# Six landing and six hi buffers, five split convolution chunks, and one tap sum, the norm's squares and the softmax scaling on TensorE

## The chip, the cores and the metric

The kernel runs on all eight cores of one Trainium2 chip, each with its own engines and its own DMA queue, and no core waits for another. The metric is the device time of the slowest core, in microseconds.

## The reference

Two layers of a streaming encoder over 512 tokens of width 1024, in float32. Every layer takes one RMSNorm of the residual through one input projection, runs a token mixer beside a cross-attention with four heads into 256 memory tokens, and adds the output projection of both; a SwiGLU feed-forward follows. Layer 0 mixes by a gated linear recurrence, layer 1 by a convolution module. What the change touches is layer 1:

```
u = a * sigmoid(gate)                       # both from the input projection, 2 x 1024 columns
y = depthwise_conv31(u) + dw_b              # causal, 31 taps for each of 1024 channels
yn = (y - mean(y)) * rsqrt(var(y) + EPS) * ln_g + ln_b
mixer = silu(yn)
s = q k^T * 128**-0.5; p = softmax(s); x_out = p v      # 4 heads of 128, 256 memory tokens
x = x + concat(mixer, x_out) @ w_out
```

## The kernel before

**Tiling.** Each core computes 64 tokens of the output. In layer 0 it works on 128 rows (its own tokens and the 64 before), and the memory's keys and values are computed by every core. All weights are therefore read by every core: 114 chunks of [128, 2048] float32, 1 MB each, one after the other in the order of `USES`: i, q, fz, xq0, kv0, g, keys1a, out0, keys1b, gu0 (22 chunks), down0 (11), vals1a, conv (6), conv3 (2), xq1 (2), vals1b, out1 (6), gu1 (22), down1 (11). conv[0] to conv[5] and conv3[0], conv3[1] are the convolution module's input projection, two chunks for each of its four pieces of 256 channels (`CONV`).

**Splits.** TensorE multiplies float32 exactly in one of two ways. A *whole* chunk goes in as float32 (`whole_rows`, `attended`). A *split* chunk is cut in two fp32r parts: ScalarE copies its high part into one of `HI` = 4 buffers wH (`hi`), VectorE writes the rest over the landed chunk itself (`lo`), and `exact` then does three matmuls for one product, wH by activation high and low, and wL by activation high. `WHOLE` and `SPLIT` list which is which, and `PLACE` gives a split chunk's number. `hi(n)` waits for the landing, and for TensorE to be done with the split chunk that had its buffer, `HI` places earlier. Both engines have their whole program written out in order; `ahead(n)` splits the chunk `AHEAD` = 3 places after n.

**Landing buffers.** SP issues each chunk's DMA (`fetch`) into a slot. There are `RAW` = 8 slots of their own and ten more that lie over tensors which are not in use at the time. `SLOT` is worked out ahead, `BEFORE[n]` is the chunk that had the slot, and the fetch waits for its `chunk_done`. A chunk listed in `ADDED` takes one of the ten for the first time, and `fetch` adds the wait that makes its tensor free (`AT_...`). SP is one queue in program order: what stands behind a waiting fetch waits too. The bias rows of layer 1 are fetched ahead of gu0[4], once out0[1] is done.

**From down0 to the convolution.** TensorE runs down0's eleven chunks, then the first half of vals1a. VectorE adds the result to the residual (`renew(6)`), TensorE turns it (`turn(MIX1)`) between the halves of vals1a, VectorE multiplies by the norm's gain (`norm_gain`), and ScalarE and VectorE make its high and low parts hn1H and hn1L. Then come the chunks of conv. For each piece VectorE adds the bias (`unit_rows`), ScalarE takes the sigmoid, VectorE multiplies (`unit`), TensorE turns (`unit_turn`) and ScalarE copies (`unit_copy`). There are eight tiles of 128 channels, r = 0 to 7. The 31 products of a tile are made by VectorE (r = 0, 2, 6), by ScalarE in 31 small instructions (r = 1, 3, 4) or by GpSimd (r = 5, 7), and VectorE sums them (`tap_sum`).

**The layer norm's tail.** After the scores and the last value rows TensorE turns half of x (`own_turn(1)`), takes the channel mean of y in three steps (`channel_mean`), turns the normalised softmax, turns the other half of x, does the attention, and takes the mean of the squares, which VectorE has summed over the eight tiles (ypart). Two matmuls of 256 columns with no use of their own (`KEEP_UP`) stand between. Then `attended` multiplies the attention's rows by out1[0] and out1[1], and `mixed` does the other four chunks of out1 once the norm's result is there.

## Time and profile before

| | us |
|---|---|
| median of three timed runs | 499.8 |
| the three runs | 499.8, 480.6, 500.18 |
| profiled execution | 483.33 |
| its span, core 1 (slowest) | 481.8 |
| the other seven cores' spans | 477.4 to 479.3 |
| TensorE busy | 464.7 |
| VectorE busy | 368.9 |
| ScalarE busy | 319.6 |

The profile is of one execution, on its slowest core. Times in its rows are microseconds from the span's start; busy time leaves out register, semaphore and DMA-issuing instructions. The page's chain of waits follows the last instruction back through what released it; here 78% of it are TensorE's instructions. A float32 matmul shows as two records of TensorE, an fp32r one and a turning as one.

### The profile page before, as it was taken

What the parts mean: (1) busy time and instruction counts of PE and PEld (TensorE: products, weight loads), DVE (VectorE), ACT (ScalarE), POOL (GpSimd) and SP (SyncE); (2) the same over time, 40 slices, a digit from 0 to 9 for tenths busy, and PEclk for the clock granted to TensorE, in tenths of its full rate; (3) what the DMA queues carried; (4) which work ended last, traced back from release to release, by engine and by line L of the source; (5) the groups of instructions that cost most, each with busy time, mean ns of one, the idle gap of its engine ahead of it and who ended that gap; (6) DMA issues with size and microseconds to landing.
All of it is one profiled execution on the core that took longest, in us unless ns stands there. A gap on an engine that the chain in (4) does not pass through costs nothing.

```text
span 481.8 us, 6880 instructions; the slowest of 8 cores (477.4 to 481.8 us)
## 1 busy us (share of the span) xinstructions
PE 464.7 (96%) x2274; PEld 367.9 (76%) x2274; DVE 368.9 (77%) x370; ACT 319.6 (66%) x416; POOL 22.9 (5%) x36
## 2 busy tenths in 40 slices
PE   6899999999999999999999999999999999999994
PEld 6388888888899899988788888876458557877772
DVE  2479875755585687877899998766787977999983
ACT  3636358632434447838987777756997878998952
POOL 0004500000000000000000000000240000000001
PEclk9899999999999999999999999999999999999998
DMA  7999169520079852489999999999999999999911
GB/s 211 320 325 326 56 187 313 199 88 0 1 234 307 333 176 87 176 263 324 347 326 333 345 335 343 338 341 337 339 333 336 333 345 335 333 338 344 353 51 22
DMA packets 17827, 125.68 MB, mean 261 GB/s; under 512 B 1976, under 2 KB 2112, under 8 KB 2944
## 3 DMA queue, kind: packets, MB, share of 16 engines
q1 hardware_dynamic: 17792, 125.24, 78.0%
q8 instruction: 19, 0.31, 0.3%
q14 instruction: 16, 0.13, 0.1%
HBM read 124.97 MB, written 0.26 MB: 260 GB/s over the span
## 4 chain that ended last, share of the span: by engine, by line
PE 78%; issue 7%; ACT 7%; DVE 4%; DMA 3%; SPq 0%; DVEq 0%; ACTq 0%
PE ps L1340 17%; PE ps L1342 16%; PE ps L1341 16%; PE ps L1674 6%; ACT wH L547 4%; DMA raw<-weights 3%; PE ps L1346 3%; PE ps L1513 3%; PE ps L1347 2%; PE ps L1769 2%; PE ps L1360 1%; PE ps L1411 1%; PE ps L1469 1%; PE ps L1415 1%; PE ps L1421 1%
## 5 line engine op out<-in xcount | busy, mean ns | idle before, releaser
L907 DVE TENSOR_TENSOR wL<-raw,wH 128x2048 fp32r<-128x2048 f32 x68 | 154.9, 2291 | 16.2 <-ACT wH L547 10.6
L547 ACT ACTIVATE wH<-raw 128x2048 fp32r<-128x2048 f32 x68 | 129.7, 1917 | 19.7 <-PE ps L1342 12.0
L907 DVE TENSOR_TENSOR lo_more<-raw_more,wH 128x2048 fp32r<-128x2048 f32 x34 | 77.7, 2291 | 7.0 <-ACT wH L547 6.9
L547 ACT ACTIVATE wH<-raw_more 128x2048 fp32r<-128x2048 f32 x34 | 64.8, 1914 | 3.7 <-PE ps L1342 2.4
L1340 PE MATMUL ps<-wH,hfH 128*128 128x512 f32 x88 | 35.4, 402 | 0.3 <-DVE lo_more L907 0.3
L1346 PE MATMUL ps<-wH,hf 128*128 128x512 f32 x84 | 34.4, 409 | 1.0 <-DVE hf L939 0.3
L1341 PE MATMUL ps<-wH,hfL 128*128 128x512 f32 x88 | 34.4, 391 | 0.0
L1340 PE MATMUL ps<-wH,hnH 128*128 128x512 f32 x72 | 28.9, 401 | 0.1
L1341 PE MATMUL ps<-wH,hnL 128*128 128x512 f32 x72 | 28.0, 389 | 0.0
L1340 PE MATMUL ps<-hnH,wH 128*128 128x512 f32 x64 | 25.6, 400 | 0.0
L1342 PE MATMUL ps<-hnL,wH 128*128 128x512 f32 x64 | 25.0, 391 | 0.0
L1341 PE MATMUL ps<-hnH,wL 128*128 128x512 f32 x64 | 24.9, 389 | 0.0
L1674 PE MATMUL ps<-raw,hn 128*128 128x512 f32 x56 | 24.9, 592 | 0.0
L662 ACT ACTIVATE sig<-ps,cst_sb 128x512 f32<-128x512 f32 x8 | 5.5, 691 | 25.5 <-PE ps L1342 25.5
L1342 PE MATMUL ps<-wL,hfH 128*128 128x512 f32 x56 | 21.9, 391 | 0.0
L1342 PE MATMUL ps<-wL,hnH 128*128 128x512 f32 x56 | 21.8, 390 | 0.0
L1346 PEld LDWEIGHTS ps<-wH,hf 128*128 128x128 f32 x84 | 15.8, 188 | 7.0 <-issue 4.2
L1340 PEld LDWEIGHTS ps<-wH,hfH 128*128 128x128 f32 x88 | 16.5, 188 | 4.4 <-issue 1.3
L1674 PEld LDWEIGHTS ps<-raw,hn 128*128 128x128 f32 x56 | 10.4, 190 | 11.6 <-issue 11.5
L1341 PEld LDWEIGHTS ps<-wH,hfL 128*128 128x128 f32 x88 | 16.6, 188 | 3.1
L1347 PE MATMUL ps<-lo_more,hf 128*128 128x512 f32 x48 | 18.8, 392 | 0.0
L1340 PE MATMUL ps<-memH,wH 128*128 128x256 f32 x64 | 18.3, 286 | 0.0
(307 smaller groups left out, 1023.5 us busy)
## 6 DMA issues: line engine op xcount, KB each, us to landing
raw<-weights SPq DMA_DIRECT2D x78, 1024.0 KB, 16.6
raw_more<-weights SPq DMA_DIRECT2D x36, 1024.0 KB, 16.9
bias_rows<-rows SPq DMA_DIRECT2D x2, 1024.0 KB, 15.0
xrow<-xw SPq DMA_DIRECT2D x3, 512.0 KB, 14.7
mrow<-mem SPq DMA_DIRECT2D x1, 1024.0 KB, 25.9
x<-xw SPq DMA_DIRECT2D x1, 512.0 KB, 4.8
out<-res SPq DMA_DIRECT2D x1, 256.0 KB, 3.0
cst_sb<-cst SPq DMA_DIRECT2D x1, 182.5 KB, 5.9
```

Source lines behind the costliest of these rows:

```text
L547: A(wH[:, i % HI, :], raw_slots[SLOT[n]], ACT.Copy).then_inc(hi_ready, 1)
L662: A(sig[:, h % 2, :], ps[:, h % 2, :], ACT.Sigmoid, bias=c1("fz", h)).then_inc(z_sig, 1)
L907: V.tensor_tensor(lo_slots[SLOT[n]], raw_slots[SLOT[n]], wH[:, i % HI, :].bitcast(F32), ALU.subtract).then_inc(lo_ready, 1)
L1340: mm(to, a[0], b[0], start=start, stop=False)
L1341: mm(to, a[1], b[0], start=False, stop=False)
L1342: return mm(to, a[0], b[1], start=False, stop=stop)
L1346: mm(to, a, b[0], start=start, stop=False)
L1347: return mm(to, a, b[1], start=False, stop=stop)
L1360: ins = nc.tensor.transpose(ps[:, 6 + g % 2, k * P:(k + 1) * P], scaled(u)[:, (4 * half + k) * P:(4 * half + k + 1) * P], ident[:, :])
L1513: ins = mm(ps[:, 6 + lv % 2, h * OWN:(h + 1) * OWN].rearrange("p (n l) -> p n l", l=L), kb[:, h, :], later, start=True, stop=True)
L1674: ins = mm(ps[:, bank, :], hn1[:, k, :], whole(n, kk), start=(k == 0), stop=(k == KT - 1))
L1769: ins = mm(ps[:, 6 + b, :], xo1[:, 2 * c + kk, :], whole(n, 2 * kk + b), start=(c == 0 and kk == 0), stop=False)
```

## The change

Three things are changed together.

1. **Buffers.** `RAW` is 6 and `HI` is 6; the bytes are the same. So there are 16 landing slots in all, for 18, and a fetch that follows a slot's release comes two chunks earlier in the order of releases. The `AT_...` points move forward by two.
2. **Splits.** conv[0] to conv[4] are split; before, these were conv[1] and conv[2]. The chunks to be split during down0 are listed in `DOWN_SPLITS`: one for each step and one more at the steps 4, 6 and 8, so that the list runs up to conv[2]. conv[3] takes conv[1]'s place in the program, conv[4] that of conv[2].
3. **The tail.** Tile 7's taps are summed by TensorE with 31 matmuls of GpSimd's products by the identity; the bias is added on the way out. The squares are taken in two halves, and TensorE sums them over the tiles in eight matmuls. The softmax is scaled in its turning: a matmul with the diagonal matrix of the reciprocals (spread_rcp) takes the place of ScalarE's four scalings and the eight turnings. `own_turn(1)` moves behind the mean, and the two matmuls of `KEEP_UP` go.

```diff
@@ -65,10 +65,10 @@
 for _name, _n, _at in USES:
     FIRST[_name] = len(STORE)
     STORE += range(_at, _at + _n)
-RAW, HI = 8, 4
-
-
-WHOLE = [FIRST["conv"]] + list(range(FIRST["conv"] + 3, FIRST["xq1"] + 2)) + [FIRST["out1"], FIRST["out1"] + 1, FIRST["gu1"] + 1, FIRST["down1"] + 3]
+RAW, HI = 6, 6
+
+
+WHOLE = list(range(FIRST["conv"] + 5, FIRST["xq1"] + 2)) + [FIRST["out1"], FIRST["out1"] + 1, FIRST["gu1"] + 1, FIRST["down1"] + 3]
 SPLIT = [n for n in range(NCH) if n not in WHOLE]
 PLACE = {n: i for i, n in enumerate(SPLIT)}
 
...
-AT_OUT = FIRST["gu0"] + 3
-AT_REST = FIRST["gu0"] + 9
+AT_OUT = FIRST["gu0"] + 1
+AT_REST = FIRST["gu0"] + 7
 ROWS_END = FIRST["conv"] + 2
-AT_ROW0 = FIRST["conv"] + 21
...
@@ -109,9 +109,12 @@
 BEFORE = [max([m for m in range(n) if SLOT[m] == SLOT[n]], default=None) for n in range(NCH)]
 HELD = [sum(SLOT[m] == SLOT[n] for m in range(n + 1)) for n in range(NCH)]
 AHEAD = 3
+
+FURTHER = (4, 6, 8)
+DOWN_SPLITS = [[SPLIT[PLACE[FIRST["down0"]] + AHEAD + i] for i in range(c + sum(e < c for e in FURTHER), c + 1 + sum(e <= c for e in FURTHER))]
+               for c in range(NB - 2)]
 WARM_UP = 11
 KEEP_WARM = 7
-KEEP_UP = 2
 
 
 COL, NCOL = {}, 0
...
         mix1 = place("mix1", [P, KT, P], F32R, at=at_mix)
...
+        tap_total = ps[:, 1, 4 * OWN:5 * OWN]
 
         def v_at(t):
 
...
@@ -439,7 +445,7 @@
                     sp.wait_ge(c_sum, SUMMED[4])
                 if n == AT_ROW1:
 
-                    sp.wait_ge(c_sum, SUMMED[7])
+                    sp.wait_ge(c_total, 1)
                 if n == AT_KEY:
 
                     sp.wait_ge(xo_acc, 2)
...
@@ -737,19 +743,20 @@
                 if j:
                     hidden_hi(j - 1)
             for c in range(NB - 2):
-                ahead(FIRST["down0"] + c)
+                for n in DOWN_SPLITS[c]:
+                    hi(n)
                 if c == 2:
                     hidden_hi(NB - 1)
 
             table_for(ACT.Sqrt)
-            hi(FIRST["conv"] + 1)
+            hi(FIRST["conv"] + 3)
             square(MIX1)
             for half in range(2):
                 ks = slice(4 * half, 4 * half + 4)
                 act.wait_ge(n_gain, 2 * MIX1 + half + 1)
                 A(hn1H[:, ks, :], hn1[:, ks, :], ACT.Copy).then_inc(unit_hi, 1)
             root(MIX1)
-            hi(FIRST["conv"] + 2)
+            hi(FIRST["conv"] + 4)
             hi(FIRST["vals1b"])
 
             def unit_copy(j):
...
@@ -797,15 +804,13 @@
             table_for(ACT.Exp)
             hi(FIRST["out1"] + 2)
             softmax_exp(1, OWN)
-            act.wait_ge(s_rcp, 1)
-            for h in range(XH):
-                ins = A(prob1[0:OWN, h, :], prob1[0:OWN, h, :], ACT.Copy, scale=small[0:OWN, ERCP + h:ERCP + h + 1])
-            ins.then_inc(s_norm, 1)
             values_copy(FIRST["vals1b"])
             act.wait_ge(pt_tr, 2)
             A(probT1[:, :, :, :], ps[:, 0, :], ACT.Copy).then_inc(pt_copy, 1)
             act.wait_ge(ln_cent, 1)
-            A(ysq[:, :, :], y[:, :, :], ACT.Square).then_inc(ln_sq, 1)
+            for half in range(2):
+                ks = slice(4 * half, 4 * half + 4)
+                A(ysq[:, ks, :], y[:, ks, :], ACT.Square).then_inc(ln_sq, 1)
             table_for(ACT.Sqrt)
             act.wait_ge(xo_blank, 1)
             act.wait_ge(xo_acc, 2)
...
@@ -1160,19 +1165,20 @@
                 if j:
                     hidden_lo(j - 1)
             for c in range(NB - 2):
-                ahead(FIRST["down0"] + c)
+                for n in DOWN_SPLITS[c]:
+                    lo(n)
                 if c == 2:
                     hidden_lo(NB - 1)
             dve.wait_ge(chunk_done, FIRST["vals1a"])
             renew(6)
-            lo(FIRST["conv"] + 1)
+            lo(FIRST["conv"] + 3)
             norm_gain(MIX1)
             mean(MIX1)
             for half in range(2):
                 ks = slice(4 * half, 4 * half + 4)
                 dve.wait_ge(unit_hi, half + 1)
                 V.tensor_tensor(hn1L[:, ks, :], hn1[:, ks, :], hn1H[:, ks, :].bitcast(F32), ALU.subtract).then_inc(unit_lo, 1)
-            lo(FIRST["conv"] + 2)
+            lo(FIRST["conv"] + 4)
             lo(FIRST["vals1b"])
 
             dve.wait_ge(in_rows1, 16)
...
@@ -1234,17 +1240,18 @@
             tap_sum(6, rows_act[:, 0, :, :], (c_prod_dve, 3))
             add_bias(6, 7)
             dve.wait_ge(s_exp, 2 * XH)
-            V.reciprocal(small[0:OWN, ERCP:ERCP + XH], small[0:OWN, ESUM:ESUM + XH]).then_inc(s_rcp, 1)
-            tap_sum(7, rows_act[:, 1, :, :], (c_prod_pool, 2))
-            add_bias(7, 8)
+            link(V.reciprocal(small[0:OWN, ERCP:ERCP + XH], small[0:OWN, ESUM:ESUM + XH]))
+            V.tensor_tensor(spread_rcp[0:OWN, :, :], ident[0:OWN, 0:OWN].unsqueeze(1).broadcast_to([OWN, XH, OWN]),
+                            small[0:OWN, ERCP:ERCP + XH].unsqueeze(2).broadcast_to([OWN, XH, OWN]), ALU.mult).then_inc(s_norm, 1)
+            dve.wait_ge(c_total, 1)
+            V.tensor_tensor(y[:, 7, :], tap_total, cst[:, COL["dwb"] + 7:COL["dwb"] + 8].broadcast_to([P, OWN]), ALU.add).then_inc(c_done, 1)
 
             columns_of = lambda name: cst[:, COL[name]:COL[name] + KT].unsqueeze(2).broadcast_to([P, KT, OWN])
             wide = lambda t: t.unsqueeze(1).broadcast_to([P, KT, OWN])
             dve.wait_ge(ln_sum, 1)
             V.tensor_tensor(y[:, :, :], y[:, :, :], wide(ps[:, 4, 0:OWN]), ALU.subtract).then_inc(ln_cent, 1)
 
-            dve.wait_ge(ln_sq, 1)
-            V.reduce_sum(ypart[:, :], ysq[:, :, :].rearrange("p k t -> p t k"), AX_X).then_inc(ln_part, 1)
+            dve.wait_ge(ln_sq, 2)
             V.tensor_tensor(y[:, :, :], y[:, :, :], columns_of("lng"), ALU.mult).then_inc(ln_scaled, 1)
             dve.wait_ge(ln_var, 1)
             link(V.tensor_scalar(yrstd[:, :], ps[:, 4, OWN:P], EPS, None, ALU.add))
...
@@ -1684,13 +1691,13 @@
                     ins = exact(ps[:, bank, :], (hn1H[:, k, :], hn1L[:, k, :]), part(n, kk), k == 0, k == KT - 1)
                 ins.then_inc(chunk_done, 1)
 
-            whole_rows(CONV[0], 0, 0)
+            split_rows(CONV[0], 0, 0)
             split_rows(CONV[0] + 1, 1, 0)
             split_rows(CONV[1], 0, 1)
             unit_turn(0)
-            whole_rows(CONV[1] + 1, 1, 1)
+            split_rows(CONV[1] + 1, 1, 1)
             pe.wait_ge(c_glu, 1)
-            whole_rows(CONV[2], 0, 0)
+            split_rows(CONV[2], 0, 0)
             unit_turn(1)
             whole_rows(CONV[2] + 1, 1, 0)
             pe.wait_ge(c_glu, 2)
...
@@ -1707,7 +1714,13 @@
             ins.then_inc(xq_tr, 1)
             values(FIRST["vals1b"], 1, 1, 2)
             scores(1, xqT1, OWN)
-            values(FIRST["vals1b"], 1, 2, 4)
+            values(FIRST["vals1b"], 1, 2, 3)
+            pe.wait_ge(c_prod_pool, 2)
+            pe.wait_ge(c_ub, 4)
+            for t in range(TAPS):
+                ins = mm(tap_total, ident[:, :], rows_act[:, 1, :, t], start=(t == 0), stop=(t == TAPS - 1))
+            ins.then_inc(c_total, 1)
+            values(FIRST["vals1b"], 1, 3, 4)
 
             def half_width(n, c, bank, a):
 
...
@@ -1769,21 +1782,18 @@
                         ins = mm(ps[:, 6 + b, :], xo1[:, 2 * c + kk, :], whole(n, 2 * kk + b), start=(c == 0 and kk == 0), stop=False)
                 ins.then_inc(chunk_done, 1)
 
-            pe.wait_ge(c_ub, 4)
-            own_turn(1)
             for i, (first, last) in enumerate(MEAN_STEPS):
                 pe.wait_ge(c_done, i + 1)
                 ins = channel_mean(4, y, first, last)
                 if i == 0:
-                    for j in range(KEEP_UP):
-                        mm(ps[:, 1, 0:256], ident[:, :], x[:, 0:256], start=True, stop=True)
                     pe.wait_ge(s_norm, 2)
                     for t in range(MT):
                         for h in range(XH):
                             at = (t * XH + h) * OWN
-                            turned_prob = nc.tensor.transpose(ps[:, 0, at:at + OWN], prob1[0:OWN, h, t * P:(t + 1) * P], ident[0:OWN, 0:OWN])
+                            turned_prob = mm(ps[:, 0, at:at + OWN], prob1[0:OWN, h, t * P:(t + 1) * P], spread_rcp[0:OWN, h, :], start=True, stop=True)
                     turned_prob.then_inc(pt_tr, 1)
             ins.then_inc(ln_sum, 1)
+            own_turn(1)
             pe.wait_ge(kv_v, 2)
             own_turn(0)
             pe.wait_ge(pt_copy, 2)
@@ -1792,8 +1802,11 @@
                     ins = mm(ps[:, 1, h * OWN:(h + 1) * OWN], vals[:, t, h * P:(h + 1) * P], probT1[:, t, h, :],
                              start=(t == 0), stop=(t == MT - 1))
             ins.then_inc(xo_acc, 1)
-            pe.wait_ge(ln_part, 1)
-            mm(ps[:, 4, OWN:P], sm(INV_D).broadcast_to([P, P]), ypart[:, :], start=True, stop=True).then_inc(ln_var, 1)
+            for r in range(KT):
+                if r % 4 == 0:
+                    pe.wait_ge(ln_sq, r // 4 + 1)
+                ins = mm(ps[:, 4, OWN:P], sm(INV_D).broadcast_to([P, P]), ysq[:, r, :], start=(r == 0), stop=(r == KT - 1))
+            ins.then_inc(ln_var, 1)
             pe.wait_ge(xo_hi, 2)
             attended(0)
             attended(1)
```

VectorE at the end of down0, before. In these rows wL and lo_more written from raw and wH are the lo parts of split chunks, actL is down0's activation, and x is the residual sum that opens layer 1.

```order
L1149 TENSOR_TENSOR actL<-ps,actH 128x256 [waits act_hi0]
L907 TENSOR_TENSOR wL<-raw,wH 128x2048 [waits hi_ready] x5
L907 TENSOR_TENSOR lo_more_122<-raw_more_121,wH 128x2048 [waits hi_ready]
L1136 TENSOR_TENSOR x<-ps,x 128x512 [waits chunk_done]
L1136 TENSOR_TENSOR x<-ps,x 128x512
L907 TENSOR_TENSOR wL<-raw,wH 128x2048 [waits hi_ready]
L932 TENSOR_TENSOR hn_94<-ps,cst_sb 128x512 [waits n_tr] x2
```

The same place now.

```order
L1154 TENSOR_TENSOR actL<-ps,actH 128x256 [waits act_hi0]
L912 TENSOR_TENSOR wL<-raw,wH 128x2048 [waits hi_ready]
L912 TENSOR_TENSOR lo_more_111<-raw_more_110,wH 128x2048 [waits hi_ready]
L912 TENSOR_TENSOR lo_more_113<-raw_more_112,wH 128x2048 [waits hi_ready]
L912 TENSOR_TENSOR lo_more_115<-raw_more_114,wH 128x2048 [waits hi_ready]
L912 TENSOR_TENSOR wL<-raw,wH 128x2048 [waits hi_ready] x4
L912 TENSOR_TENSOR lo_more_121<-raw_more_120,wH 128x2048 [waits hi_ready]
L1141 TENSOR_TENSOR x<-ps,x 128x512 [waits chunk_done]
L1141 TENSOR_TENSOR x<-ps,x 128x512
L912 TENSOR_TENSOR wL<-raw,wH 128x2048 [waits hi_ready]
```

Six splits stood between actL and the residual sum, now there are nine: those of conv[0], conv[1] and conv[2] have come ahead of it. ScalarE's order is the same, with the table load for the square root behind the ninth.

TensorE in the layer norm's tail, before: from the last value rows (memH) to the attended chunks (xo).

```order
L1342 MATMUL ps<-wL,memH 128x512
L1745 MATMUL ps<-ident,x 128x64 x4
L1750 MATMUL ps<-y,small 128x64 x6
L1779 MATMUL ps<-x,ident 128x256 x2
L1784 MATMUL ps<-ident,prob_129 128x64 x8
L1750 MATMUL ps<-y,small 128x64 x2
L1745 MATMUL ps<-ident,x 128x64 x4
L1792 MATMUL ps<-probT_130,vals 128x64 x8
L1796 MATMUL ps<-ypart,small 128x64
L1769 MATMUL ps<-raw,xo_133 128x512 x8
```

The same stretch now, from the taps (rows_act) on; the last six matmuls of the value rows stand between the taps and the mean.

```order
L1721 MATMUL ps<-rows_act,ident 128x64 x31
L1347 MATMUL ps<-wH,memH 128x512
L1348 MATMUL ps<-wH,memL 128x512
L1349 MATMUL ps<-wL,memH 128x512
...
L1763 MATMUL ps<-y,small 128x64 x6
L1793 MATMUL ps<-spread_rcp,prob_128 128x64 x8
L1763 MATMUL ps<-y,small 128x64 x2
L1758 MATMUL ps<-ident,x 128x64 x8
L1802 MATMUL ps<-probT_129,vals 128x64 x8
L1808 MATMUL ps<-ysq,small 128x64 x8
L1782 MATMUL ps<-raw,xo_133 128x512 x8
```

The 31 tap matmuls are new, and the mean of y now comes at once behind the value rows, with both halves of x turned behind it. The mean of the squares is eight matmuls for one.


## Rows read from the trace of the kernel before

**Rows 1.** The page, its first lines.
```profile
span 481.8 us, 6880 instructions; the slowest of 8 cores (477.4 to 481.8 us)
PE 464.7 (96%) x2274; PEld 367.9 (76%) x2274; DVE 368.9 (77%) x370; ACT 319.6 (66%) x416; POOL 22.9 (5%) x36
```

**Rows 2.** The cores: span and mean granted clock.
```profile
core 1: 481.8 us, clock 0.989
...
die 0 (median of its cores): 478.1 us, clock 0.995
```

**Rows 3.** Stretches of core 1: busy us (count) of each engine, PEclk, DMA, GB/s.
```profile
201.00:206.00 5.00, 5.00 (x23) 4.13 (x23) 4.76 (x4) 3.85 (x2) 0.00 (x0) 1.00 0.00 0
300.00:330.00 30.00, 30.00 (x131) 23.58 (x130) 22.02 (x18) 18.87 (x17) 0.31 (x1) 1.00 1.00 339
372.00:446.00 74.00, 71.54 (x322) 52.58 (x323) 67.19 (x68) 64.07 (x65) 0.00 (x0) 0.98 1.00 338
```

**Rows 4.** The timeline of SP's queue: the bias rows' issue.
```profile
203.80 0.33 SPq L468 DMA_DIRECT2D bias_rows<-rows  x1
```

**Rows 5.** SP's issue line at 191.5 to 192.8 us, and landing.
```profile
L446 SPq DMA_DIRECT2D raw_more<-weights x2: 327/336/344, 191.6 to 192.1; - x2
...
DMA to landing us min/median/max: 6.0/7.6/9.2
```

**Rows 6.** The same at 305 to 306 us: conv[2].
```profile
L446 SPq DMA_DIRECT2D raw<-weights x1: 328/328/328, 305.2 to 305.2; - x1
...
DMA to landing us min/median/max: 13.0/13.0/13.0
```

**Rows 7.** The timeline of VectorE: start, us taken, instruction, idle before.
```profile
316.08 1.29 DVE L1136 TENSOR_TENSOR x<-ps,x 128x512 f32<-128x512 f32 x2 [3.86 <-PE ps L1342]
317.29 2.28 DVE L907 TENSOR_TENSOR wL<-raw,wH 128x2048 fp32r<-128x2048 f32 x1
319.48 1.28 DVE L932 TENSOR_TENSOR hn<-ps,cst_sb 128x512 f32<-128x512 f32 x2
...
321.03 0.69 DVE L1174 TENSOR_TENSOR hn1L<-hn,hn1H 128x512 fp32r<-128x512 f32 x1
```

**Rows 8.** The timeline of ScalarE, the same columns.
```profile
309.85 1.28 ACT L604 ACT_TABLE_LOAD   x1
...
312.20 1.92 ACT L547 ACTIVATE wH<-raw 128x2048 fp32r<-128x2048 f32 x1 [0.86 <-DMA raw<-weights]
```

**Rows 9.** The chain of waits in order of time: start, us, what.
```profile
322.33 3.43 PE ps L1674 x8
...
364.16 0.84 PE ps L1745 x8
365.00 1.34 PE ps L1750 x12
366.34 0.92 PE ps L1779 x4
...
367.33 0.69 PE ps L1784 x8
```

**Rows 10.** The timeline of TensorE: two matmuls, twelve apart, of split conv[1].
```profile
326.30 0.39 PE L1340 MATMUL ps<-wH,hn1H 128*128 128x512 f32 x1
...
329.02 0.39 PE L1340 MATMUL ps<-wH,hn1H 128*128 128x512 f32 x1
```

**Rows 11.** Groups of ScalarE at 331 to 360 us: busy, mean ns, idle before.
```profile
L769 ACT ACTIVATE rows_act<-ub,cst_sb 128x64 f32<-128x64 f32 x62 | 15.7, 399 | 0.1
```

**Rows 12.** The timeline of TensorE: the attended chunks.
```profile
372.16 8.80 PE L1769 MATMUL ps<-raw,xo 128*128 128x512 f32 x16 [0.35 <-ACT xo L812]
```

**Rows 13.** A stretch of TensorE: busy, granted clock, DMA share, GB/s.
```profile
372.00:376.00 4.00, 3.84 (x5) 0.57 1.00 334
```

**Rows 14.** The timelines of ScalarE and VectorE at 461 to 466 us.
```profile
462.27 1.92 ACT L547 ACTIVATE wH<-raw 128x2048 fp32r<-128x2048 f32 x1 [4.56 <-PE ps L1347]
...
464.29 2.29 DVE L907 TENSOR_TENSOR wL<-raw,wH 128x2048 fp32r<-128x2048 f32 x1 [1.92 <-ACT wH L547]
```

More of the change, by code:

```diff
@@ L80 @@
 AT_STATE = FIRST["g"] + 1
-AT_OUT = FIRST["gu0"] + 3
-AT_REST = FIRST["gu0"] + 9
+AT_OUT = FIRST["gu0"] + 1
+AT_REST = FIRST["gu0"] + 7
 ROWS_END = FIRST["conv"] + 2
-AT_ROW0 = FIRST["conv"] + 21
-AT_BIAS = FIRST["conv"] + 17
-AT_MEM = FIRST["conv"] + 23
-AT_ROW2 = FIRST["conv"] + 20
-AT_ROW1 = FIRST["conv"] + 22
-AT_KEY = FIRST["conv"] + 26
+AT_ROW0 = FIRST["conv"] + 19
+AT_BIAS = FIRST["conv"] + 15
+AT_MEM = FIRST["conv"] + 21
+AT_ROW2 = FIRST["conv"] + 18
+AT_ROW1 = FIRST["conv"] + 20
+AT_KEY = FIRST["conv"] + 24
 ADDED = {AT_VALUE: VALUE_SLOT, AT_STATE: MIX_SLOT, AT_STATE + 1: ROW_SLOTS[0], AT_STATE + 2: ROW_SLOTS[1], AT_OUT: ROW_SLOTS[2],
@@ L263, in build @@
         halves = place("halves", [P, 2, BLK], at=at_f)
+        spread_rcp = place("spread_rcp", [P, XH, OWN], at=at_f + 2 * KB)
         mix1 = place("mix1", [P, KT, P], F32R, at=at_mix)
@@ L302, in build @@
             "glu", "sig", "u", "tr", "ub", "prod_pool", "prod_dve", "prod_act", "sum", "done"))
-        ln_sum, ln_cent, ln_sq, ln_part, ln_scaled, ln_var, ln_ms, ln_root, ln_norm, ln_silu, ln_hi, ln_lo = (sem("ln_" + n) for n in (
-            "sum", "cent", "sq", "part", "scaled", "var", "ms", "root", "norm", "silu", "hi", "lo"))
+        ln_sum, ln_cent, ln_sq, ln_scaled, ln_var, ln_ms, ln_root, ln_norm, ln_silu, ln_hi, ln_lo = (sem("ln_" + n) for n in (
+            "sum", "cent", "sq", "scaled", "var", "ms", "root", "norm", "silu", "hi", "lo"))
         r_out, r_out_dve, r_fold, r_gu, r_gu_fold, r_root, r_root_copy = (sem(n) for n in (
@@ L308, in build @@
         dw_turned = sem("dw_turned")
+        c_total = sem("c_total")
         fin_spread, fin_copied = sem("fin_spread"), sem("fin_copied")
```

3 lines of the change are left out of this document (1 added, 2 removed).

## The prediction

> **What bounds the kernel now.** I read the page first, then the cores, the stretches, the timelines of the two places that the diff touches, and the chain of waits. The profiled execution took 483.33 us, a span of 481.8 us on core 1 and 1.5 us around it [rows 1]; TensorE is busy 96% of it. Of the three timed runs one is at 480.6 us and two are at about 500 us, so the median of 499.8 us lies 16.5 us above the execution that I argue from. My sum, and the number that I predict, is for an execution like the profiled one. Core 1 is 3.7 us over its die's median [rows 2]; part of that is the clock, see below.
>
> Three limits take turns. From about 206 us the DMA queue never rests: 339 GB/s at 300 to 330 us and 338 GB/s at 372 to 446 us, a share of 1.00 [rows 3]. One chunk is 1.05 MB, so it takes 1.05/0.339 = 3.1 us. Before that the queue had rested: nothing moved at 201 to 206 us [rows 3], since the bias rows were only issued at 203.80 us [rows 4]. From about 393 us VectorE is the limit, busy 67.2 of the 74 us at 372 to 446 us [rows 3]. In between TensorE runs without a gap, and in the layer norm the chain runs through its small matmuls.
>
> **Part 1: six landing buffers for eight.** Each weight chunk is now issued when an older one is done, two places later. While the queue is saturated that costs nothing, since the landing order and rate stay. It costs at the restart at 204 us: gu0[2] and gu0[3], which were through before the pause, now wait for out0[0] and out0[1]. The bias rows wait for out0[1] too, so it was done at 203.7 us, and out0[0] one split chunk (2.7 us) earlier, at 201.0 us. A chunk issued to an empty queue lands 6.0 us later [rows 5], so data flows 6.0 - 3.1 = 2.9 us after the issue. So the queue restarts at 203.9 instead of 206.7 us, 2.8 us sooner, with 2 x 3.1 = 6.2 us more to move: every later chunk lands 3.4 us later. I take 3; the bounds are 0 and 6.2.
>
> **Part 2: the splits at the end of down0.** conv[2] was issued at 305.17 us and landed 13.0 us later, at 318.2 us [rows 6]. Before, ScalarE split it only after the norm's copies. Now its two splits stand ahead of the residual sum that opens the layer, on both engines. That sum started at 316.08 us [rows 7]. That a split waits for its chunk there is visible already: at 312.20 us ScalarE waited 0.86 us for the DMA [rows 8]. Step by step, with the shift of 3: conv[2] lands at 321.2; hi 1.92 us to 323.1; lo 2.29 us to 325.5; the sum, 1.29 us, to 326.8. Behind it stands conv[3]'s lo. Its hi follows the table load (1.28 us plus 0.2) and runs from 324.7 to 326.6, its lo from 326.8 to 329.1. Then the gain (1.28 us) to 330.4, two small ones of 0.3 us and the first half of hn1L (0.69 us) to 331.4 [rows 7, 8]. conv[0], now split, needs that half; before it started at 322.33 us [rows 9]. **+9.1 us.** Without the shift it is +6.1 us; with the shift at 6.2 us it is +12.3 us. SP also waits for what TensorE does late, but nothing that it fetches then is used before 345 us.
>
> **Part 3: three more chunks split.** A whole chunk is eight records in 3.43 us [rows 9]; a split chunk is twelve matmuls, 329.02 - 326.30 = 2.72 us [rows 10]. Three chunks are 3 x 0.71 = 2.1 us of TensorE. Only conv[0]'s 0.7 us lies ahead of the first unit that ScalarE's taps wait for. After that ScalarE's 93 taps stand nearly without idle time (0.1 us before them [rows 11]), and the query rows are copied behind them, so they hold what follows. I take **-0.7 us** (bounds 0 and -2.1).
>
> **Part 4: the layer norm's tail.** Small f32 matmuls of 64 columns go at 0.84/8 = 0.105 us a record, or 1.34/12 = 0.112, and a matmul has two records [rows 9]. Added to TensorE: the taps, 31 x 2 x 0.105 = 6.5 us; the softmax turning as matmuls, 16 x 0.105 - 0.69 = 1.0 us; the squares, 14 more records x 0.112 = 1.6 us. Removed: the two keep-up matmuls, 0.92 us [rows 9], and about 0.9 us of waits in that stretch. DVE's tap sum of 2.2 us, its sum of squares and ScalarE's four scalings vanish, but they ran beside TensorE. Sum: **+7.3 us** at the start of attended(0). If the freed waits were all of the chain there, it would be +3; that is my lower bound.
>
> **Part 5: behind it.** The 16 records of the attended chunks took 8.80 us [rows 12], against 2 x 3.43 = 6.9 us at full clock, since the granted clock was 0.57 at 372 to 376 us [rows 13]. The new order keeps TensorE busy up to there, but then DVE's splits hold the mixed chunks. **-1.5 us.** Such a fall costs 1.9 us where it comes, and the new idle spell of 8 us ahead of the turning at 326 us may bring one: 0 to +1.9, taken at 0. In gu1 DVE is the limit and all stays shifted. At the end ScalarE waited 4.56 us for a hi buffer (TensorE's chunk_done) and DVE behind it 1.92 us [rows 14]; with six hi buffers that wait goes: **-1.9 us.** What is late next there is the last chunk, but it has over 4 us.
>
> Sum: 9.1 - 0.7 + 7.3 - 1.5 - 1.9 = +12.3 us, 483.3 + 12.3 = **495.6 us**, 2.6% slower.
>
> The taps read their moving operand with a step of 31 elements, 124 bytes; the rows above are of dense operands. The Trainium skill (SBUF — State Buffer, "Door 1: The DMA port swizzle") says that reads are fast only while they stay in a 16-byte line, so a step of up to four f32 is free and a longer one pays. No row of this trace has such a step, so it is a rival below.
>
> **Rivals.**
> - *Strided taps cost twice.* Then 6.5 us more stand on TensorE between the scores and the last value rows: 502 us. Against: the weight loads beside the records may hide it.
> - *No wait at conv.* If conv[2] were there in time, parts 3 to 5 remain: 483.3 - 2.1 + 7.3 - 1.5 - 1.9 = 485 us. It would need a landing some 8 us sooner (the sum opens at 316.08, two splits take 4.3 us); rows 3 and 6 speak against it.
> - *The tail hides its matmuls.* Part 2 stays and part 4 is 0: 488 us.
> - *Faster.* The tail is DVE's: the tap sum (2.2 us), the sum of squares (1.0 us) and the scaling (1.7 us, ScalarE) were what was waited for. Place: the stretch from 364 to 372 us. Price: -4.9 us, with -2.1, -1.9 and -1.5 it gives 473 us. It decides where conv[2] lands before 312 us and the taps fit into a pause of TensorE. The chain shows TensorE and no pause [rows 9], so this is unlikely.
>
> **How the numbers follow.** Forecast 0.68, strided taps 0.12, no wait at conv 0.10, tail hidden 0.06, faster 0.04. 2% is 9.7 us, about what a measurement of this kernel tells from no change: the border is 493.0 us. The forecast's own range is 490 to 500 us (shift at 0: -3; a clock fall: +1.9, ACT's taps not holding: -1.4), and some 0.1 of its chance lies under 493. So slower 0.70, within 2% 0.26, faster 0.04. The range takes in the no-wait case and the strided one: 485 to 503.
>
> **What would show it.** Part 2: DVE's residual sum starts at about 325 us, with idle time ahead of the lo before it put down to ScalarE or the DMA; conv[0] starts near 331 us. Part 4: 62 records of the taps take 6.5 us, and attended(0) starts some 16 us later than 372 us. Part 5: no wait of ScalarE for TensorE before the last hi's. Part 1: gu0[4] lands at about 217 us. It is wrong if the residual sum starts before 320 us, or if the layer norm's sum is not behind the last value rows.

## The result, and the profile after

The changed kernel took 502.9 and 503.8 us, the kernel before 480.6 and 481.4 us: **a ratio of 1.047, 95% interval 1.041 to 1.052, slower.** The medians shown with the result, 511.5 and 490.6 us, each take in slower executions too, in which cores of a die run at 0.81 of the clock for a long stretch (159 to 162 us in the traces below); these are left out below, except where both sides of a ratio have them. Against the profiled execution of before (483.33 us) the profiled one of after is 19.6 us longer; 12.3 were forecast.

The page of after, core 7, and the cores; they answer to [rows 1, 2].

```profile
span 501.2 us, 7079 instructions; the slowest of 8 cores (492.5 to 501.2 us)
PE 477.8 (95%) x2366; PEld 385.8 (77%) x2366; DVE 371.9 (74%) x372; ACT 321.0 (64%) x416; POOL 22.8 (5%) x36
...
PEclk9999999999999999999999999899997899999998
```
```profile
core 0: 500.4 us, clock 0.977
...
core 2: 492.5 us, clock 0.990
...
core 4: 500.1 us, clock 0.972
...
core 7: 501.2 us, clock 0.974
```

Two things are to be seen. PEclk has two dents, in slices 26 and 31 to 32, where [rows 3] stood at 1.00 and 0.98. And three cores, 0, 4 and 7, stand at 500 to 501 us, the other five at 492.5 to 494.5 us.

Where the time came from is read best over all eight cores, from the signals that the trace records when a chunk's last matmul is done (medians of the eight cores, us; the last chunk's signal comes about 1 us behind the end of the span; the forecast is that of the prediction's own parts):

| until | before | after | added since the line above | forecast |
|---|---|---|---|---|
| conv[0] done | 323.3 | 332.4 | +9.1 | +8.4 (9.1 - 0.7) |
| xq1[1] done | 353.6 | 361.4 | -1.3 | 0 |
| vals1b done | 361.6 | 376.8 | +7.4 | +6.5 |
| out1[0], the first attended chunk, done | 373.3 | 389.4 | +0.9 | +0.8 and -1.5 |
| end | 479.0 | 495.4 | +0.3 | -1.9 |
| slowest core's end | 482.7 | 502.1 | +3.0 over the median | 0 |

*The residual sum.* Three timelines of core 2, ScalarE, VectorE, TensorE (start, us taken, instruction, idle before), which answer to [rows 7, 8]:

```profile
317.26 1.91 ACT L553 ACTIVATE wH<-raw_more 128x2048 fp32r<-128x2048 f32 x1 [3.92 <-DMA raw_more<-weights]
319.19 1.28 ACT L610 ACT_TABLE_LOAD   x1
```
```profile
319.27 2.29 DVE L912 TENSOR_TENSOR lo_more<-raw_more,wH 128x2048 fp32r<-128x2048 f32 x1 [3.54 <-ACT wH L553]
321.48 1.28 DVE L1141 TENSOR_TENSOR x<-ps,x 128x512 f32<-128x512 f32 x2
322.70 2.29 DVE L912 TENSOR_TENSOR wL<-raw,wH 128x2048 fp32r<-128x2048 f32 x1
324.91 1.28 DVE L937 TENSOR_TENSOR hn<-ps,cst_sb 128x512 f32<-128x512 f32 x2
```
```profile
315.49 0.39 PE L1349 MATMUL ps<-wL,memH 128*128 128x512 f32 x1
322.42 1.94 PE L1367 MATMUL ps<-ident,x 128*128 128x128 f32 x8 [6.54 <-DVE x L1141]
324.01 0.78 PE L1347 MATMUL ps<-wH,memH 128*128 128x512 f32 x1
324.59 0.63 PE L1348 MATMUL ps<-wH,memL 128*128 128x512 f32 x1
```

ScalarE waits 3.92 us for conv[2] to land, VectorE 3.54 us for its hi, and TensorE idles 6.54 us until the residual sum is there. This is the chain that was forecast, link by link; over the eight cores the sum starts at 321.5 to 323.8 us, where "about 325" was forecast.

*The clock.* Stretches of core 2, then of core 0: busy us of PE, PEld, DVE, ACT and POOL, PEclk, DMA share, GB/s.

```profile
316.00:320.00 4.00, 0.00 (x0) 0.00 (x0) 0.73 (x1) 2.72 (x2) 0.00 (x0) 0.85 1.01 342
320.00:324.00 4.00, 1.58 (x8) 1.61 (x9) 4.00 (x4) 3.73 (x5) 0.00 (x0) 0.50 0.48 176
...
380.00:384.00 4.00, 4.00 (x38) 4.00 (x37) 0.69 (x1) 2.14 (x4) 0.00 (x0) 1.00 1.02 344
```
```profile
376.00:380.00 4.00, 4.00 (x32) 3.77 (x31) 0.03 (x1) 1.02 (x1) 0.00 (x0) 1.00 0.63 190
380.00:384.00 4.00, 4.00 (x27) 3.93 (x26) 1.38 (x2) 2.80 (x5) 0.00 (x0) 0.69 0.99 293
384.00:388.00 4.00, 4.00 (x20) 4.00 (x20) 0.00 (x0) 0.38 (x1) 0.00 (x0) 0.50 1.02 283
```

There are two falls to half (1.2 for 2.4 GHz) that matter. One begins on every core at 318 to 321 us, in TensorE's idle spell, and lasts 6.8 or 10.2 us. The other begins at 380 to 383 us on cores 0, 4 and 7 alone and lasts 10.2 or 13.7 us, and TensorE did not idle before it on any of the three (core 0: 4.00 of 4 us). From vals1b's end to out1[0]'s end these three take 17.6 to 19.2 us and the other five 12.6 or 12.7. These 4.9 to 6.6 us are nearly the whole difference between the two groups of cores. Core 7, the slowest, was also 1.1 us behind the median at conv[0], and its clock fell once more, at 474.7 us for 3.4 us.

Groups of small matmuls (busy us, mean ns), core 2 and core 0:

```profile
L1721 PE MATMUL ps<-rows_act,ident 128*128 128x64 f32 x62 | 7.5, 297 | 0.0
L1793 PE MATMUL ps<-spread_rcp,prob 64*128 64x64 f32 x16 | 2.0, 275 | 0.0
L1808 PE MATMUL ps<-ysq,small 128*128 128x64 f32 x16 | 1.9, 275 | 0.0
```
```profile
L1808 PE MATMUL ps<-ysq,small 128*128 128x64 f32 x16 | 3.6, 421 | 0.0
```

The taps' 62 records take 7.5 us, not 6.5; the same sixteen records of the squares take 1.9 us on core 2 and 3.6 on core 0, at half clock.

### The profile page after: what moved, and what is told of

The parts are those of the page before. It is cut to its first block, busy times and chain, and to the rows that moved or that the text cites. A ratio compares the mean times of both kernels' runs of the same rounds, so it can differ in the third digit from the quotient of the medians.

```text
span 501.2 us, 7079 instructions; the slowest of 8 cores (492.5 to 501.2 us)
## 1 busy us (share of the span) xinstructions
PE 477.8 (95%) x2366; PEld 385.8 (77%) x2366; DVE 371.9 (74%) x372; ACT 321.0 (64%) x416; POOL 22.8 (5%) x36
## 4 chain that ended last, share of the span: by engine, by line
PE 81%; ACT 6%; DMA 5%; issue 3%; DVE 3%; ACTq 0%; DVEq 0%; SPq 0%
PE ps L1347 15%; PE ps L1349 15%; PE ps L1348 15%; PE ps L1353 5%; PE ps L1354 4%; ACT wH L553 4%; DMA raw_more<-weights 4%; PE ps L1681 3%; PE ps L1520 2%; PE ps L1782 2%; PE ps L1367 2%; PE ps L1407 1%; PE ps L1721 1%; DVE lo_more L912 1%; PE ps L1418 1%
## 5 line engine op out<-in xcount | busy, mean ns | idle before, releaser
L912 DVE TENSOR_TENSOR wL<-raw,wH 128x2048 fp32r<-128x2048 f32 x63 | 143.3, 2288 | 18.7 <-ACT wH L553 17.7
L553 ACT ACTIVATE wH<-raw 128x2048 fp32r<-128x2048 f32 x63 | 119.4, 1912 | 14.5 <-DMA raw<-weights 14.3
L912 DVE TENSOR_TENSOR lo_more<-raw_more,wH 128x2048 fp32r<-128x2048 f32 x42 | 95.3, 2284 | 10.0 <-ACT wH L553 9.9
L553 ACT ACTIVATE wH<-raw_more 128x2048 fp32r<-128x2048 f32 x42 | 79.8, 1915 | 9.8 <-DMA raw_more<-weights 5.7
L1354 PE MATMUL ps<-lo_more,hf 128*128 128x512 f32 x52 | 20.4, 392 | 0.0
L1349 PE MATMUL ps<-wL,hfH 128*128 128x512 f32 x48 | 18.8, 392 | 0.0
L1349 PE MATMUL ps<-memL,wH 128*128 128x256 f32 x64 | 18.1, 283 | 0.0
L1347 PE MATMUL ps<-wH,actH 128*128 128x512 f32 x44 | 17.3, 393 | 0.0
## 6 DMA issues: line engine op xcount, KB each, us to landing
raw<-weights SPq DMA_DIRECT2D x70, 1024.0 KB, 12.3
xrow<-xw SPq DMA_DIRECT2D x3, 512.0 KB, 14.4
```

What stands on the lines that cost most here:

```text
L553: A(wH[:, i % HI, :], raw_slots[SLOT[n]], ACT.Copy).then_inc(hi_ready, 1)
L912: V.tensor_tensor(lo_slots[SLOT[n]], raw_slots[SLOT[n]], wH[:, i % HI, :].bitcast(F32), ALU.subtract).then_inc(lo_ready, 1)
L1347: mm(to, a[0], b[0], start=start, stop=False)
L1349: return mm(to, a[0], b[1], start=False, stop=stop)
L1354: return mm(to, a, b[1], start=False, stop=stop)
```

## Experiments

**1. The parts apart.** Four kernels, on one chip, on which the kernel before took 481.0 to 481.6 us.

*Buffers alone:*
```
-RAW, HI = 8, 4
+RAW, HI = 6, 6
```
with the helper transfers moved as in the change.

> The kernel before with six hi and six raw buffers alone (and the moved helper transfers that go with them); no further split chunk, no change in the tail. Theory A (the ring's restart is absorbed): gu0[4] lands some 3 us later than before but nothing that TensorE waits for does, conv[0] starts at 322 +- 1 as before, and the last third of the second feed-forward gets back the 1.9 us that it lost in waits for a hi buffer: 478 to 480 us against the kernel before's 481. Theory B (my forecast's part 1): all landings after 204 us stay 3 us late, conv[2] lands at about 320 and the convolution's rows end 2 to 3 us later: 482 to 484 us. The spell of the clock at half level after 318 us that all cores of the changed kernel show should be absent in A, as TensorE's idle time before the convolution is that of the kernel before.

Measured: ratio 1.002 (1.000 to 1.004), so the time lies between the two theories. gu0[4] lands at 215.1 (median of the cores) against 211.6, conv[2] at 318.1 against 316.4, conv[0] is done at 322.9 against 323.3: theory A up to there. But the end came 1.0 us later (480.0 against 479.0, medians of the cores), not 1.9 sooner. The timeline of ScalarE at the end, core 0, which answers to [rows 14]:

```profile
461.50 1.92 ACT L547 ACTIVATE wH<-raw_more 128x2048 fp32r<-128x2048 f32 x1 [1.14 <-DMA raw_more<-weights]
463.97 1.92 ACT L547 ACTIVATE wH<-raw_more 128x2048 fp32r<-128x2048 f32 x1 [0.55 <-DMA raw_more<-weights]
```

The wait for a hi buffer is gone, and in its place stands one for the landing. Two raw buffers fewer cost the stream its lead: on this core gu1[8] is issued at 373.2 and not at 366.5 us, and down1[10] lands at 463.8 and not at 458.1 (medians of the cores: 463.8 and 461.3; core 0 was the earliest of before). The old wait had not been on the path either: in the kernel before, TensorE ends down1[9] on core 2 at 467.43 us, and the last lo is ready at 467.43 too.

*Buffers and splits, the tail of before.*

> The changed kernel with the layer norm's tail of before (tile 7's taps summed by VectorE, squares by VectorE, softmax scaled by ScalarE); the buffers and the five split chunks stay. Theory A (two independent losses): the wait for conv[2]'s lo ahead of the residual sum costs 7.3 us at conv[0], the three further splits give 2.1 back, the end gives 2: about 484 to 486 us, every core with a fall of the clock at 318 to 321 us, and none in 375 to 395 us, so that the eight cores lie within 3 us of each other. Theory B (the falls of the clock in the tail come from the idle spell at 320 us and not from the tail's own matmuls): three cores still fall after 375 us and the slowest core lies some 7 us above the others.

Measured: 489.5 and 489.9 us, ratio 1.018 (1.015 to 1.021). On the four cores that never ran at 0.81 conv[0] is done at 332.5 (+9.2), xq1[1] at 361.5, so conv[0] to xq1[1] takes 29.0 us for 30.4: two splits at 0.7 each, conv[0]'s own lies before it. All eight cores fell at the idle spell, these four at 319 to 323 us, and none fell in the tail: theory A, but 4 us later than it said, as I had taken its 7.3 us from core 2, the best of eight.

*The tail alone:*

> The kernel before with the changed layer norm's tail alone: tile 7's taps and the squares summed by TensorE, softmax scaled in its turning; buffers and splits as before. Theory A (the tail's own work and a fall of the clock that its small matmuls bring): output rows of the second mixer start 8 us later on a core that keeps its clock, 488 us, and on some cores the clock falls for 7 to 14 us between 370 and 390 us, which puts the slowest core at 492 to 497 us. Theory B (a fall of the clock needs the idle spell ahead of the convolution too): no core falls in the tail, 487 to 489 us.

Measured: 496.0 us. Seven of eight cores fell at 371 to 376 us, for 13.7 us each; from vals1b to out1[0] they take 19.2 us and the eighth, core 1, 12.6. The idle spell ahead of the convolution is not needed for the fall: theory A.

*Splits without the early conv[2]:* four chunks, and on both engines
```
-            hi(FIRST["conv"] + 3)
             square(MIX1)
...
             root(MIX1)
-            hi(FIRST["conv"] + 4)
+            hi(FIRST["conv"] + 2)
+            hi(FIRST["conv"] + 3)
```

> As the run without the changed tail, but conv[2]'s hi and lo stand behind the units' hi and lo, not ahead of the residual sum, and four chunks are split instead of five (conv[4] whole). Theory A (the wait for conv[2] in front of the residual sum is the whole loss at the convolution): conv[0] starts at 322 to 323 us as before, no core falls at 318 us, the two further splits give about 1.4 us back and the end 2: 477 to 479 us. Theory B (ScalarE's taps bind the convolution, splits give little): conv[0] at 322 and 480 to 482 us.

Measured: 484.6 us, above both theories. No core fell at 318 us, and conv[0] is done at 324.0 (median), 8.5 us sooner than with conv[2] in front. So the early split is the loss. The gain did not come, though: conv[0] to xq1[1] takes 31.2 us, more than the 30.4 of before. VectorE and TensorE on core 2:

```profile
322.93 4.49 DVE L912 TENSOR_TENSOR wL<-raw,wH 128x2048 fp32r<-128x2048 f32 x2
327.34 0.74 DVE L1191 SCALAR_TENSOR_TENSOR glu<-ps,small,bias_rows 128x512 f32<-128x512 f32 x1
```
```profile
329.32 0.41 PE L1666 MATMUL ps<-ident,urow 128*128 128x128 f32 x2 [1.21 <-DVE urow L1198]
```

A third lo now stands between the units' lo and the first unit's rows, and TensorE waits 1.21 us for them. A late split loads VectorE where the first unit needs it. With conv[3] split as well and nothing waited for, the stretch should have taken 29.7 us; the wait is most of the 1.5 us that are missing. Three cores also had a fall of 3.4 us in the tail.

**2. Which part of the tail brings the clock down.** On the next chip the kernel before ran at 480.0 to 481.2 us.

*Taps alone* (squares, scaling and the two wide matmuls of KEEP_UP as before, the latter into bank 0):

> The kernel before with tile 7's taps summed by TensorE and nothing else of the change; the squares, the softmax's scaling and the two wide matmuls that keep TensorE up (now into bank 0) stay. In the run with the tail alone the last value chunk of vals1b was done 7.0 us later than before. Theory A (a long stretch of 64-column matmuls brings the clock down, whichever they are): +7.3 us of taps, less the 0.5 us that TensorE idles there in the kernel before, on a core that keeps its clock: 486 us; falls of 6.8 to 13.7 us between 370 and 385 us on most cores, slowest core 489 to 493 us. Theory B (the fall needs the squares and the turning by matmul behind the taps as well, or the missing wide matmuls): no fall longer than the 3.4 us of the kernel before, 486 to 488 us.

*The tail alone with eight wide matmuls* (four behind the taps, four behind the mean's first step):
```
+                    for j in range(4):
+                        mm(ps[:, 0, 0:256], ident[:, :], x[:, 0:256], start=True, stop=True)
                     pe.wait_ge(s_norm, 2)
```

> The run with the tail alone, and in it eight matmuls of 256 columns into a bank that nothing reads (four behind the taps, four behind the first step of the mean). They cost TensorE 8 x 0.42 = 3.4 us if it waits for nothing there. Theory A (the clock falls because the stretch holds only narrow matmuls; seven of eight cores fell for 13.7 us, which cost each 6.6 us): no core falls, or for 3.4 us at most; a core that kept its clock ends 3.4 us later (491 to 492), the slowest core comes out at 491 to 493 us, no later than the 494 to 496 us of the tail alone. Theory B (the fall has nothing to do with the width): seven cores fall again and the slowest lies at 497 to 500 us.

*The tail without the taps* (VectorE sums them as before):

> The kernel before with the changed tail except for the taps: squares summed by TensorE and softmax scaled in its turning, own_turn(1) behind the mean, no wide matmuls; tile 7's taps are summed by VectorE as before. Theory A (length of the narrow stretch): it is some 1.3 us longer than in the kernel before, out1[0] is done 12 to 14 us after vals1b against 11.6, falls stay at 3.4 us on a few cores: 481 to 484 us. Theory B (the missing wide matmuls bring the fall, the taps only the 7.3 us): most cores fall by 6.8 us or more and the slowest comes to 486 us or more.

*The tail alone, products laid down by tap:*
```
-                ins = mm(tap_total, ident[:, :], rows_act[:, 1, :, t], ...
+                ins = mm(tap_total, ident[:, :], by_tap[:, t, :], ...
```

> The run with the tail alone, but GpSimd lays tile 7's products down by tap, so that TensorE reads 64 adjacent values for each tap and not 64 values 124 bytes apart. Theory A (the stride costs TensorE some 12%): the 62 records take 6.5 us in place of 7.5 and everything behind comes about 1 us earlier; GpSimd's product may take longer but ends well ahead of the taps. Theory B (the 0.117 us of a record is the price of any such matmul in this place): 7.3 to 7.5 us as with the stride. Theory C (GpSimd's strided write is much slower and the taps wait for it): an idle spell of TensorE ahead of the taps.

*The changed kernel with KEEP_UP's two matmuls, the kernel before without them:*

> The changed kernel with one thing put back: the two matmuls of 256 columns that the change took out from behind the first step of the mean (here into bank 0). They cost TensorE 2 x 2 x 0.19 to 0.26 = 0.8 to 1.0 us. Theory A (the clock falls because the change replaced wide matmuls by narrow ones in a stretch that had hardly any wide ones): cores that kept their clock end 0.9 us later (495 to 496), no core falls for longer than 3.4 us in the tail, the slowest core is at 495 to 498 us against 502.9 of the changed kernel. Theory B (the fall comes from the added narrow matmuls and two wide ones do not matter, eight did): some cores fall for 10 to 14 us as before, slowest 501 to 504 us.

> The kernel before without its two wide matmuls behind the first step of the mean, nothing else. Theory A (they alone hold the clock there): most cores fall for 6.8 to 13.7 us after 365 us, slowest core 485 to 488 us. Theory B (their removal matters only together with the added squares and the turning by matmul): falls as in the kernel before, 3.4 us on two cores, time 480 to 481.5 us, or 0.9 us less where no core falls.

*The tail without the taps, with two wide ones behind the mean's first step, and then two more ahead of the squares:*

> The run with the changed tail except for the taps, and with the two matmuls of 256 columns put back behind the first step of the mean. Without them all eight cores fell for 10 to 14 us. Theory A (the two wide ones hold the clock as long as the stretch is not much longer than in the kernel before): no core falls for more than 3.4 us, out1[0] is done 13 to 14 us after vals1b, slowest core 481 to 483 us. Theory B (squares and turning by matmul behind the mean, twenty narrow matmuls more, are what brings the fall): at least four cores fall for 10 us or more, 486 to 489 us.

> The run without the taps and with two wide matmuls behind the first step of the mean, and two more directly ahead of the squares' matmuls (0.8 us more of TensorE if it waits for nothing there). Theory A (a wide one is needed in each part of the narrow stretch): at most one core falls for 10 us or more where five did; out1[0] is done 14.4 us after vals1b on all others, slowest core 482.5 to 484 us. Theory B (TensorE's narrow matmuls themselves bring it, wherever a few wide ones stand): half of the cores or more fall, 487 to 490 us.

Measured, in one table. "Wide" is the number of matmuls of 256 columns in the tail. "Falls" counts the cores of the profiled execution, of eight, whose clock fell within the tail for at least 6.8 us; the next columns are the us from vals1b's end to out1[0]'s end on a core without any fall there, and with one. The last column takes in every execution of the kernel. It leaves out the cores with the long stretch at 0.81 (mean granted clock under 0.967), and counts those whose mean granted clock was 0.987 or less, for the two changed kernels 0.980 or less, as they fall at the idle spell too. In the traces exactly the cores that fell in the tail for 10.2 us or more lie under these bounds.

| kernel | wide | falls | without | with | all executions |
|---|---|---|---|---|---|
| before | 2 | 0 (two of 3.4 us) | 11.7 | 13.4 | 0 of 334 |
| taps alone | 2 | 0 (one of 3.4 us) | 11.6 | 13.3 | 0 of 34 |
| before without KEEP_UP | 0 | 8 | | 16.0 to 17.6 | 21 of 26 |
| tail without taps | 0 | 8 | | 18.5 to 20.2 | 30 of 30 |
| the same | 2 | 5 | 13.6 | 18.5 to 20.2 | 16 of 40 |
| the same, two places | 2 + 2 | 2, of 6.8 us | 14.5 | 17.7 | 3 of 16 |
| tail alone | 0 | 7 | 12.6 | 19.2 | 17 of 24 |
| tail alone, taps dense | 0 | 3 | 12.6 | 17.6 to 19.2 | 3 of 8 |
| tail alone | 4 + 4 | 1 | 14.4 | 19.4 | 9 of 32 |
| the change | 0 | 3 | 12.6 | 17.6 to 19.2 | 11 of 28 |
| the change | 2 | 5 | 13.6 | 18.5 to 20.2 | 7 of 18 |

Stretches of TensorE (busy, PEclk, DMA share, GB/s): taps alone, core 3; the kernel before without KEEP_UP, core 3; the tail without taps with two wide ones, core 0.

```profile
372.00:376.00 4.00, 3.88 (x37) 1.00 1.01 301
376.00:380.00 4.00, 3.64 (x10) 1.00 0.99 315
```
```profile
364.00:368.00 4.00, 3.16 (x19) 0.63 0.98 328
368.00:372.00 4.00, 4.00 (x21) 0.50 1.01 354
```
```profile
364.00:368.00 4.00, 4.00 (x33) 0.95 1.00 305
368.00:372.00 4.00, 4.00 (x21) 0.50 0.97 348
```

TensorE ahead of the softmax's turning, core 3 of the kernel before with KEEP_UP's two matmuls and then without them (start, us taken, instruction, idle before):

```profile
363.55 1.08 PE L1779 MATMUL ps<-x,ident 128*128 128x256 f32 x4
364.70 0.68 PE L1784 MATMUL ps<-ident,prob 64*128 64x64 f32 x8
```
```profile
364.84 0.94 PE L1784 MATMUL ps<-ident,prob 64*128 64x64 f32 x8 [0.98 <-ACT prob L802]
```

What follows:
- *The taps alone* took 488.1 and 488.3 us. xq1[1] to vals1b takes 7.3 us more and nothing else changes: theory B, with no long fall on 34 cores. A string of 62 narrow matmuls between wide ones did not bring the clock down.
- *KEEP_UP's two matmuls hold the clock in the kernel before.* Without them all eight cores fell, and the kernel took 485.8 and 486.6 us. (Beside it the kernel before gave no time that can be compared; its 480 to 481.6 us are from other chips.) Theory A. What it does not show is that their width does it: they also fill a gap. Without them TensorE idles for 0.98 us on every core until the softmax is scaled, and the clock falls within 1.6 us of the end of this gap. The tail without taps and without wide ones (489.7 to 490.5 us, theory B) has such a gap too, of 0.6 us on every core.
- *The squares and the turning by matmul, own_turn(1) moved behind them, bring the fall even with the two kept*: five of eight cores, 16 of 40 over all executions, theory B. So it is not the missing wide ones alone, and no gap either, as here TensorE never idled ahead of the fall. Cores that never ran at 0.81 end at up to 486.9 us. With two more ahead of the squares two cores fell in the profiled execution, for 6.8 us, and 3 of 16 over all for longer: near theory A, but the wide ones cost 0.9 us a pair.
- *Eight wide matmuls* in the tail alone: 495.5 to 497.4 us, 1.0325 (1.028 to 1.037). In the profiled execution seven cores keep their clock and pay 1.7 and 1.8 us for the two groups of four; over all executions 9 of 32 cores fell for long where 17 of 24 did without them, neither with a gap in TensorE's work. So with the wide ones the fall came less often, as theory A has it (the two kernels ran on different chips), but they did not prevent it, and the time lies between the two theories' and is no shorter than without them.
- *In the changed kernel* the two did not help: five falls against three, and 7 of 18 cores against 11 of 28 over all executions. My theory A failed. (Its times, 519.1 to 524.8 us, all have the stretch at 0.81 in them and are not compared.) The same with two places, below, had every core at 0.81 of the clock for most of the time from 332 us on:

> The changed kernel with two wide matmuls behind the first step of the mean and two directly ahead of the squares. Theory A: the fall at the idle spell (318 to 321 us) stays on every core, that of the tail goes (at most one core), the slowest core comes to 497 to 499 us, against 502.9 of the changed kernel. Theory B: three or more cores fall in the tail, 502 to 505 us.

All eight fell in the tail, for 6.8 to 13.7 us; with the clock at 0.81 before and behind the fall it neither confirms theory A nor refutes it.
- *Dense taps.* The groups of the tail alone with the stride (core 3), and without it:

```profile
L1715 PE MATMUL ps<-rows_act,ident 128*128 128x64 f32 x62 | 7.5, 297 | 0.0
```
```profile
L1716 PE MATMUL ps<-rows_act,ident 128*128 128x64 f32 x62 | 7.0, 274 | 0.0
```

A step of 124 bytes costs 0.5 of 7.5 us, which is between theories A and B; the one execution took 493.2 us. The rest of the miss, 0.5 us, is there with adjacent values too: a record took 0.113 us, not 0.105.

**3. A version that takes what paid.** conv[0] alone is split as well, in the loop of the down projection, where it has landed; eight and four buffers and the tail stay.

```
-                ahead(FIRST["down0"] + c)
+                for n in DOWN_SPLITS[c]:
+                    hi(n)
...
-            whole_rows(CONV[0], 0, 0)
+            split_rows(CONV[0], 0, 0)
```

> The kernel before with conv[0] split as well, its hi and lo in the loop of the down projection ahead of the residual sum, where it has landed by 309 us; buffers as before. In the run without the changed tail each of the three further split chunks took 0.7 us less of TensorE and nothing waited for them. Theory A (the splits pay once nothing waits): conv[0] takes 2.7 us in place of 3.4, everything behind comes 0.7 us earlier: 480.3 us against 481. Theory B (VectorE's and ScalarE's work binds the convolution): no difference in xq1's end.

> The same and two more matmuls of 256 columns, one ahead of the wait for the squares' sum and one ahead of the wait for attended's hi, where TensorE idles 0.1 and 0.4 us. They cost 0.4 to 0.5 us on a core that keeps its clock. Theory A (wide matmuls hold the clock): no core has the 3.4 us fall at 370 us that two cores of the kernel before had (1.9 us each); the slowest core is at 479.5 to 480.5 us. Theory B: the falls stay, 481 to 482 us.

> The kernel before with conv[0] split as well, once more, beside undisturbed runs of the kernel before if this chip gives them: every core 0.7 us (0.15%) earlier at the end of xq1, ratio 0.997 to 0.999 by my theory; 1.000 if VectorE's two added microseconds in the down projection cost what the split gives.

> The same with two more wide matmuls in the tail. If they take away the 3.4 us falls at 370 us that cost the slowest core 1.9 us, and cost 0.4 us themselves: ratio 0.995 to 0.998; if not, 0.4 us later than the run without them.

Measured: 480.2 and 480.8 us, with xq1[1] done at 352.8 (median) against 353.6; neither the kernel before nor the one with two more wide matmuls gave a time that compares with it there. The second comparison gives 0.9985 (0.996 to 1.001), and with two more wide matmuls 0.9996 (0.998 to 1.002). The 0.8 us is in the trace; that it makes the kernel faster is not shown. The two more wide matmuls show no gain. No kernel here is measurably faster than the kernel before.

## Why the prediction was wrong

The direction was right, and the mechanism of the largest term, but the executions came out at 502.9 and 503.8 us, 7 to 8 us over the forecast and at the upper edge of the range (503 us), and the median of 511.5 us outside it. The steps that failed are Part 5, which took the clock's falls at nothing and the end at -1.9 us, and the size of Part 4's taps. Step by step:

- **Part 1, +3 us.** Right at the restart: gu0[4] lands at 215.2 (median) and not at 211.6, +3.6; core 7, the page's, has 216. At conv[2] 2.0 of it are left; what gave the rest back was not followed.
- **Part 2 with conv[0]'s split, +8.4 us.** Measured +9.1. conv[0] is done 13.9 us after conv[2] lands. The forecast's links give 12.9 (331.4 - 321.2, and 2.7 for conv[0]). VectorE's and ScalarE's links took their forecast times; what was missing is the fall at the idle spell, taken at 0: on core 2 the turning takes 1.94 us, for 1.03 in the kernel before, and the first matmuls behind it 0.78 and 0.63 us in place of 0.39 [rows 10]. So that this term came out so close is in part luck: 1.0 us less of the shift and 1.0 us more in the links cancel. Splitting conv[2] later took 8.5 us away.
- **Part 3, -0.7 us.** Undersized: with conv[2] split early all three splits paid, 2.1 us. That ScalarE's taps hold what follows [rows 11] was a wrong reading: no idle time ahead of an engine's work does not say that others wait for it.
- **Part 4, +7.3 us.** +8.3 without a fall: the taps 7.4 for 6.5, the rest 0.9 for 0.8. I took the cheapest row of a small matmul, 0.105 us, where the row beside it had 0.112. On the stride, the run with dense taps says 0.5 us of 7.5. The Trainium skill ("SBUF — State Buffer", "Door 1: The DMA port swizzle") says that each access to a new 16-byte line pays a penalty; here every element is in a new line, and the penalty is 7%, far from the twice of my rival.
- **Part 5, the clock: the step that failed most.** I gave the attended chunks 1.5 us back, since TensorE would be kept busy up to them, and bounded a fall by the 1.9 us that one of 3.4 us had cost [rows 12, 13]. In fact falls of 10.2 to 13.7 us came, at 4.9 to 6.6 us each, and in a stretch in which TensorE was never idle. The slowest core ends 3.0 us further behind the median than before; with the 1.5 that did not come it is 4.5 us of the 7 missed. The change had taken out two matmuls whose only work was to prevent such falls, and I booked them as 0.92 us saved. That alone is not the cause, though: put back, they left as many cores falling.
- **Part 5, the end, -1.9 us.** The wait was there to be removed, but TensorE's own work ended at the same moment. Measured +0.3 us in the change, and +1 with the buffers alone, where the last landings are late; in the change TensorE ends down1[9] over 2 us after the last lo is ready (cores 0 and 2), so there it waits for none.

The difference adds up: 0.7 - 1.3 + 0.9 + 0.1 + 1.5 + 2.2 + 3.0 = 7.1 of the 7.3 us over the forecast. No rival came true: the splits did wait, the strides did not double, the tail hid nothing.

What stays open: why the same narrow matmuls bring a fall on some cores and not on others of one execution; which of the squares, the turning by matmul and the place of own_turn(1) counts; whether KEEP_UP's matmuls work by their width or by filling the gap; and why the changed kernel fell on 11 of 28 cores where its tail alone fell on 17 of 24.

## What to carry over

An instruction whose result nobody reads is there for a reason; before it is counted as time saved, run the kernel without it alone, and look what fills its place, here a gap of 0.98 us. Price an added string of small matmuls at both levels of the clock, and read the slowest core, not the median, when only some cores fall. A wait that is listed before an engine's work is worth something only if the next engine has nothing else to do until then; and a split placed ahead of a residual sum puts a DMA landing on the path of every engine.
